# A hybrid decoder layer on eight cores: the folded attention weights woven into the first mixer tile

**Profile.** One profiled execution on the slowest core, in us unless ns is written; L12 is line 12 of the kernel. 1 busy time (PEld: TensorE's weight loads), 2 busy tenths in 40 slices (PEclk: granted clock), 3 DMA queues, 4 the chain that ended last, 5 costly groups with the idle time before them and its releaser, 6 DMA issues.

```text
span 1035.8 us, 17515 instructions; the slowest of 8 cores (1029.8 to 1035.8 us)
## 1 busy us (share of the span) xinstructions
PE 948.0 (92%) x4746; PEld 454.6 (44%) x4837; DVE 450.7 (44%) x720; ACT 393.3 (38%) x752; POOL 458.9 (44%) x462
## 2 busy tenths in 40 slices
PE   4788787888999988899999999999999999999995
PEld 1244543453454544444444444444444444444453
DVE  3668529434757758555553133222211111111446
ACT  2557334346355563745653112111111111111343
POOL 1636149156365964678812544232333333332210
PEclk9899899999999988899999999999999999999998
DMA  8999830281320032034009610009002200000224
GB/s 206 256 207 204 137 59 1 100 208 30 95 71 1 19 146 42 1 91 73 1 2 156 94 36 1 1 9 155 1 1 43 40 1 1 1 1 1 82 83 163
DMA packets 17318, 72.94 MB, mean 70 GB/s; under 512 B 2640, under 2 KB 4816, under 8 KB 13136
## 3 DMA queue, kind: packets, MB, share of 16 engines
q0 software_dynamic: 5184, 32.70, 18.9%
q1 hardware_dynamic: 12048, 39.13, 11.7%
HBM read 89.85 MB, written 14.68 MB: 101 GB/s over the span
## 4 chain that ended last, share of the span: by engine, by line
PE 75%; DVE 7%; ACT 6%; issue 5%; DMA 4%; POOL 2%; DVEq 0%; another core or an unknown queue 0%; ACTq 0%; SPq 0%; POOLq 0%
PE psum L372 29%; PE psum L761 20%; PE psum L717 4%; PE psum L621 4%; PE psum L611 3%; PE psum L387 2%; PE psum L533 2%; DMA sb_wreg<-w_out 2%; PE psum L484 2%; PE psum L361 2%; PE psum L426 1%; PE psum L813 1%; POOL sb_scr L1729 1%; DVE sb_scr L1269 1%; DMA sb_wreg<-w_in 1%
## 5 line engine op out<-in xcount | busy, mean ns | idle before, releaser
L372 PE MATMUL psum<-sb_scr,sb_wreg 128*128 128x512 bf16 x1234 | 290.8, 386 | 9.0 <-ACT sb_scr L1030 3.5
L1408 DVE TENSOR_TENSOR sb_xt<-sb_xt,psum 128x512 f32<-128x512 f32 x184 | 124.4, 686 | 321.2 <-PE psum L761 266.4
L1936 POOL TENSOR_TENSOR sb_scr<-sb_scr 128x512 bf16<-128x512 f32 x128 | 132.5, 1039 | 254.8 <-ACT sb_scr L1192 254.8
L1192 ACT ACTIVATE sb_scr<-psum 128x512 f32<-128x512 f32 x128 | 76.4, 597 | 348.6 <-PE psum L372 324.0
L372 PEld LDWEIGHTS psum<-sb_scr,sb_wreg 128*128 128x128 bf16 x1264 | 123.9, 99 | 158.7 <-issue 19.6
L761 PE MATMUL psum<-sb_scr,sb_wreg 128*128 128x512 bf16 x720 | 161.6, 379 | 1.0
L1238 DVE SCALAR_TENSOR_TENSOR sb_scr<-sb_xt,sb_gains,psum 128x512 bf16<-128x512 f32 x128 | 87.0, 741 | 70.5 <-ACT psum L852 70.5
L761 PEld LDWEIGHTS psum<-sb_scr,sb_wreg 128*128 128x128 bf16 x736 | 72.0, 98 | 87.3 <-issue 1.7
L1717 POOL TENSOR_TENSOR sb_scr<-sb_xt 128x512 bf16<-128x512 f32 (+1 forms) x72 | 77.2, 1098 | 47.0 <-PE psum L361 39.5
L387 PE MATMUL psum<-sb_wreg,sb_scr 128*128 128x512 bf16 x252 | 57.5, 379 | 4.1 <-ACT sb_scr L880 3.8
L621 PE MATMUL psum<-sb_wreg,sb_scr 128*128 128x512 bf16 x248 | 59.7, 389 | 0.9 <-issue 0.3
(11 more groups left out here) (155 smaller groups left out, 1138.4 us busy)
## 6 DMA issues: line engine op xcount, KB each, us to landing
sb_wreg<-w_ff POOLq DMA_DIRECT2D x12, 1024.0 KB, 13.6
sb_xt<-xp SPq DMA_DIRECT2D x16, 512.0 KB, 7.6
sb_xt<-x SPq DMA_DIRECT2D x16, 512.0 KB, 13.4
y<-sb_xt SPq DMA_DIRECT2D x16, 512.0 KB, 3.1
sb_scr<-w_ff POOLq DMA_DIRECT2D x4, 1024.0 KB, 20.5
sb_wreg<-w_in POOLq DMA_DIRECT2D x3, 1024.0 KB, 28.4
sb_wreg<-w_in POOLq DMA_DIRECT2D x4, 512.0 KB, 8.9
sb_wreg<-w_xk POOLq DMA_DIRECT2D x2, 1024.0 KB, 18.7
```

The costliest lines, as they stand in the source:

```text
L372: ins = pe.matmul(bank[b], w[:, kc, c0:c0 + 128], src[:, kc, :], start=(kc == 0), stop=(kc == 7))
L1192: a.activation(out=rtmp[i % 3], in_=bank[b], func=AF.Relu).then_inc(s_relu, 1)
L1408: v.tensor_tensor(x[:, dc, :], x[:, dc, :], bank[b], ALU.add).then_inc(s_res, 1)
L1936: p.tensor_tensor(uT[c % 2][:, fc, :], r, r, ALU.mult).then_inc(s_u, 1)
```

**Old kernel.**

| | us |
|---|---|
| median of 3 runs | 1040.38 (1038.97 to 1041.43) |
| profiled execution | 1037.37, span 1035.8 |
| TensorE busy | 948.0 (92% of the span) |
| GpSimd busy | 458.9 (44%) |
| VectorE busy | 450.7 (44%) |
| ScalarE busy | 393.3 (38%) |

**Task.**

```python
h = rmsnorm(x, norm_mix_g)
q_pre, f_pre, i_pre, g_pre, p = split(h @ w_in)          # 5 parts of 512
f = lb + (1 - lb) * sigmoid(f_pre); k = 1 - f; q = silu(q_pre)
o = gated_linear_recurrence(q, k, i_pre, log f)           # 4 heads, state 128x128
o_a = rmsnorm_per_head(o) * silu(g_pre)
o_b = multiscale_pool(p)                                  # windows 2, 4, 8, 16, then a map per group
x = x + concat(o_a, o_b) @ w_out
hq, hm = rmsnorm(x, norm_x_g), rmsnorm(mem, norm_mem_g)   # 256 memory tokens, 4 heads of 256
x = x + softmax((hq @ w_xq) @ (hm @ w_xk).T / 16) @ (hm @ w_xv) @ w_xo
x = x + square(relu(rmsnorm(x, norm_ffn_g) @ w_ff1)) @ w_ff2
return rmsnorm(x, final_norm_g)
```

**Modification.** The fold's products are split into `fold_A` and `fold_VO`, and one product (two halves) is issued behind each projection of the first mixer tile: A behind f and q, VO behind g and v. The order becomes f, q, g, v where it was f, v, q, g; the spilled A comes ahead of VO. ScalarE's and VectorE's evictions (`copy_stage`) are split in the same way. The sums, squares and norm of the second tile (m1) move to the prefix, behind the projections of the memory's values. The second pair of heads of the first tile (scan, extraction, subtraction, products) moves to the next tile, as tiles 1 and 2 already had it (`LATE`); on GpSimd the products of that pair follow behind the load of `w_out`, and one pooling window stands ahead of the next squares in place of two.

```diff
-LATE = (1, 2)
+LATE = (0, 1, 2)
...
-            return sqp[kc] if NI[n] <= NI["m0"] else sq[kc % 2]
+            return sqp[kc] if NI[n] <= NI["m1"] else sq[kc % 2]
...
-                    if nm == "xk":
-                        sums("m0", 2 * jp)
-                        sums("m0", 2 * jp + 1)
+                    n = "m0" if nm == "xk" else "m1"
+                    sums(n, 2 * jp)
+                    sums(n, 2 * jp + 1)
...
-            def fold_attention():
-                pe.wait_ge(s_kva, 4)
-                pe.wait_ge(s_kvd, 4)
+            def fold_A(dc):
+                if dc % 4 == 0:
+                    pe.wait_ge(s_kva, 4)
+                    pe.wait_ge(s_kvd, 4)
+                    pe.wait_ge(kv_in["xq"][dc // 4], 16)
+                for hp in range(2):
+                    b = take(("A", dc, hp), "P", ((s_kvd if hp else s_kva), 4 + dc + 1))
...
+            def fold_VO(i):
+                h, mc = divmod(i, 2)
                 for half in range(2):
                     pe.wait_ge(kv_in["xo"][half], 16)
...
+                    b = take(("VO", i, half), "P", ((s_kvd if half else s_kva), 12 + i + 1))
...
                 if i == 0:
                     for h in range(4):
                         f_proj(4, h, "P")
+                        fold_A(h)
+                    for h in range(4):
+                        head("q", h)
+                        fold_A(4 + h)
+                    for h in range(4):
+                        head("g", h)
+                        fold_VO(h)
                     for n in range(4):
                         v_proj(4, n, "P")
-                    for h in range(4):
-                        head("q", h)
-                        sums("m1", 2 * h)
-                        sums("m1", 2 * h + 1)
-                    for h in range(4):
-                        head("g", h)
+                        fold_VO(4 + n)
                     p_proj(1)
-                    fold_attention()
                     return
...
# ScalarE
+            rs("m1")
             copy_p(0, range(4))
-
             for h in range(4):
                 tanh_f(4, h)
+                copy_stage(h)
+            for h in range(4):
+                silu_q(0, h)
+                copy_stage(4 + h)
+            for h in range(4):
+                silu_g(0, h)
+                copy_stage(8 + h)
             ln_f(4, 0)
             copy_v(4, 0)
+            copy_stage(12, 13)
             exps(0, 0)
+            copy_v(4, 2)
+            copy_stage(14, 15)
             ln_f(4, 1)
-            copy_v(4, 2)
-            exps(0, 1)
-            rs("m1")
-            for h in range(4):
-                silu_q(0, h)
-            for h in range(4):
-                silu_g(0, h)
             copy_p(1, range(4))
-            copy_stage()
...
# VectorE
+            wait_full(("halo",))
+            norm("m1", xt[:, MSLOT[1]], hT[1])
...
+            copy_stage(*range(12))
             scan(0, 0)
             scan(0, 1)
+            copy_stage(12)
             extract(0, 0)
             sub(0, 0)
             copy_v(4, 1)
+            copy_stage(13)
+            mult_qe(0, 0)
+            mult_qe(0, 1)
             mult_ke(0, 0)
             mult_kx(0, 0)
-            scan(0, 2)
-            scan(0, 3)
+            copy_stage(14)
             copy_v(4, 3)
-            extract(0, 1)
-            sub(0, 1)
-            mult_ke(0, 1)
-            mult_kx(0, 1)
-            wait_full(("halo",))
-            norm("m1", xt[:, MSLOT[1]], hT[1])
-            for h in range(4):
-                mult_qe(0, h)
-            copy_stage()
+            copy_stage(15)
...
# GpSimd
             squares("m0", xt[:, MSLOT[0]], loaded(MSLOT[0], 2))
+            squares("m1", xt[:, MSLOT[1]], loaded(MSLOT[1], 2))
...
                 if i == 0:
-                    next_squares((0, 1))
-                    windows(0, (0, 1, 2))
-                    next_squares(range(2, 8))
-                    windows(0, (3,))
+                    windows(0, (0, 1, 2, 3))
                 elif i == 1:
-                    kd_of(0, 1)
-                    decayed_q(0, 1)
                     wait_full(("VO", 7, 1))
...
-                    windows(1, (0, 1))
+                    kd_of(0, 1)
+                    decayed_q(0, 1)
+                    windows(1, (0,))
                     next_squares(range(8))
-                    windows(1, (2, 3))
+                    windows(1, (1, 2, 3))
```

More of the change, by code:

```diff
@@ L496, in pe_prog @@
             prefix_states(3, 1)
-            def fold_attention():
-                pe.wait_ge(s_kva, 4)
-                pe.wait_ge(s_kvd, 4)
+            def fold_A(dc):
[5 more added lines that the diff above has]
+                    b = take(("A", dc, hp), "P", ((s_kvd if hp else s_kva), 4 + dc + 1))
+                    for hh in range(2):
+                        for e in range(2):
+                            j = 4 * hp + 2 * hh + e
+                            ins = pe.matmul(bank[b][:, 256 * hh:256 * hh + 256],
+                                            xq_w[dc // 4][:, j, 128 * (dc % 4):128 * (dc % 4) + 128], kT[:, j, :],
+                                            start=(e == 0), stop=(e == 1))
+                    ins.then_inc(full[b], 1)
@@ L525, in p_proj @@
+                    for e in range(2):
+                        ins = pe.matmul(bank[b], vT[:, 2 * h + e, 128 * mc:128 * mc + 128], xo_w[half][:, 2 * h + e, :],
+                                        start=(e == 0), stop=(e == 1))
+                    ins.then_inc(full[b], 1)
             def p_proj(m):
@@ L952, in act_prog, with copy_stage @@
             kdT_copy(3, 1)
-            def copy_stage():
-                for i in range(16):
+            def copy_stage(*units):
+                for i in units:
                     if i >= 4:
                         a.wait_ge(st_out[i // 2 % 2], 16 * (i // 4))
-                    b = wait_full(("VO", i, 0) if i < 8 else ("A", i - 8, 0))
+                    b = wait_full(("A", i, 0) if i < 8 else ("VO", i - 8, 0))
                     a.activation(out=stage[i // 2 % 2][:, i % 2, 0:512], in_=bank[b], func=AF.Copy,
-                                 scale=1.0 if i < 8 else 1.0 / 16).then_inc(s_kva, 1)
+                                 scale=1.0 / 16 if i < 8 else 1.0).then_inc(s_kva, 1)
             def scale_pool():
@@ L1341, in dve_prog, with copy_stage @@
             steps(3)
-            def copy_stage():
-                for i in range(16):
+            wait_full(("halo",))
+            norm("m1", xt[:, MSLOT[1]], hT[1])
+            def copy_stage(*units):
+                for i in units:
                     if i >= 4:
                         v.wait_ge(st_out[i // 2 % 2], 16 * (i // 4))
-                    b = wait_full(("VO", i, 1) if i < 8 else ("A", i - 8, 1))
-                    v.tensor_scalar(stage[i // 2 % 2][:, i % 2, 512:1024], bank[b], 1.0 if i < 8 else 1.0 / 16, 0.0, ALU.mult,
+                    b = wait_full(("A", i, 1) if i < 8 else ("VO", i - 8, 1))
+                    v.tensor_scalar(stage[i // 2 % 2][:, i % 2, 512:1024], bank[b], 1.0 / 16 if i < 8 else 1.0, 0.0, ALU.mult,
                                     ALU.add).then_inc(s_kvd, 1)
@@ L1710, in squares @@
                     if n in SQ4:
[L1711 to L1714, removed]
+                        p.wait_ge(s_sum, i - 3)
+                    elif NI[n] > NI["m1"]:
+                        p.wait_ge(s_sum, i - 1)
                     else:
@@ L1985, in sp_prog @@
                 s.wait_ge(s_kvd, 4 + 2 * i + 2)
-                dst = vo_d if i < 4 else a_d
+                dst = a_d if i < 4 else vo_d
                 s.dma_start(out=dst[:, 2048 * (i % 4):2048 * (i % 4) + 2048],
```

**Predicted.** TensorE, running thinly, was taken as the bound where the change acts. The first tile takes 48.4 + 6.5 = 55 us for 67.5, less 1.7 in the prefix: 10.8 gained, so 1030.4 us, 8 in 10 between 1026.5 and 1034.5.

**Effect.** Run time went down by 1.0%.

The median is 1029.39 us against 1039.89 for the kernel before (the three runs of its table and a fourth), 10.5 us less; the ratio is 0.9897, 95% interval 0.9877 to 0.9916. The profiled execution after took 1029.18 us, its slowest core 1027.6. The profiled execution of before, 1037.37 us, lay 2.5 us under that median, so that the two traces together show 8.2 us of the 10.5. (Executions that were disturbed on one die count in the medians but are left out of every ratio.)

A forecast was written before the change was run, and what follows sets the result against it.

The forecast's parts named there:

- The waits that the change was to remove: First mixer tile, TensorE: 17 of 67.5 us are waits and a slow stretch; the change removes most of these.
- The items that it names: First tile waits: squares 2.8, silu 3.5, fold evictions and spills 2.5 and 1.2; 16 matmuls in 6.4 for 3.5 us.
- The price in the prefix: Prefix: the second tile's norm and 8 sums move there, where VectorE stands idle, adding 1.7 us on the path.
- The new waits at the tile's end: End of first tile: TensorE waits 2.4 and 3.7 us because VectorE does other work ahead of its value copy and evictions.
- worst case: First tile's end: new waits drop TensorE to 0.4 us a matmul instead of 0.22; chance of slower 0.03.
- The second pair in the next tile: Next tile: the pair lands on a VectorE that waits there; late squares on GpSimd may cost 1 us.
- two steps that promised too much: First tile with prefix: 10.8 us gained; next tile: late squares on GpSimd may cost 1 us.
- The feared case: Pooling projection and next tile's first 50 matmuls run slow, some 15 us, giving 1044 us; chance of slower 0.03.

**Why the prediction was right, and where its steps missed.**

**The main cause: the fold's 16 products, laid one behind each projection, hide their evictions and spills, and fill the time in which TensorE waited.** With the weaving alone, norm and second pair left in the first tile, the kernel took 0.9876 of the time before (0.9855 to 0.9897). "Alone" takes in the new order of the projections, of the spills and of GpSimd's work in the next tile, which no run separates from it. With the norm in the prefix alone the kernel took 1.0002 (0.9973 to 1.0030). The whole change took 0.9897: 1029.39 us, against 1030.4 forecast in a range from 1026.5 to 1034.5.

With norm and second pair moved and no weaving it took 1.0009, but not because the two moves do nothing: the first tile, with the end of the prefix, was 6.4 us shorter, where the whole change made it 9.0 shorter. The next tile was 11.2 us longer, as its masked scores waited 12.7 us on the slowest core for the fold's last spill, which was issued within a microsecond of two loads of `w_out`, 1 MB each. That the loads held the spill up is read from the trace and not tested. So weaving is enough for the gain; that nothing else would have done is not shown.

**The waits that the change was to remove.** The prediction counted 17 us of waits and slow matmuls in the first tile's 67.5 and had most of them go; the trace after shows 56.8 us for the tile, with fifteen of sixteen units of projection and product following each other without a wait, 2.6 us apart as forecast. That mechanism was right. The items that it names add up to 12.9 us, though; four waits of 0.23 to 1.09 us on the same core make 2.7 more. It had the 2.8 us for squares go by the norm's move, and the 3.5 us for the silu by the norm's and the late pair's. As a pair these moves do remove both waits, as the kernel without weaving shows; the norm's move by itself does not pay, as TensorE then waited 2.0 us for a bank and 4.1 us for the silu and the time did not move beyond its interval. And neither is needed: woven alone, with the sums still in the tile, there was no wait for squares and none for the silu. For the squares two things changed. A unit of projection, product and sums lasts 3.0 us instead of 2.2, and GpSimd made them faster (before, then woven alone):

```profile
161.18 9.37 POOL L1717 TENSOR_TENSOR sb_scr<-sb_xt 128x512 bf16<-128x512 f32 x6 [0.26 <-PE psum L361]
...
163.24 2.04 POOL L1730 TENSOR_TENSOR sb_scr<-sb_xt 128x512 bf16<-128x512 f32 x2 [0.99 <-PE psum L361]
```

That is 1.56 and 1.02 us a square. VectorE was busy for 8.5 us of the 9.3 in the first case and for 1.8 of the 8.1 us around the other squares; that this is the reason is not tested.

**The price in the prefix.** Forecast: 1.7 us for 8 sums. Measured between the two transposes that enclose them: 7.4 us before (124.45 to 131.88) and 9.2 after (124.66 to 133.82). Right. It bought nothing that the times show: woven alone, with the sums in the tile, the kernel took 0.9876, and with norm and sums in the prefix and the pair kept 0.9868, with intervals that overlap.

**The new waits at the tile's end.** Forecast: 2.4 us before the last value projection and 3.7 before the pooling projection, for work that VectorE does ahead of its evictions (6.1 us, which the sum takes as 6.5). Measured: 0.42 and 4.27 us. Together 4.7 for 6.1; but the term that was missing is the clock: behind the longer wait the 24 matmuls took 8.12 us instead of 5.34, at a granted clock of 0.83 in the window around them:

```profile
185.00:205.00 20.00, 14.87 (x56) 5.74 (x54) 13.18 (x18) 7.14 (x12) 8.16 (x5) 0.83 0.61 148
```

The same had followed the 3.5 us wait before, where 16 matmuls took 6.36 us, and the forecast used that only for its worst case. So 7.5 us stood there for 6.1, and the tile took 56.8 us for 55. With the last evictions put first, the wait fell to 1.16 us, the 24 matmuls to 5.34, and the kernel took 1025.38 us. VectorE's order is what makes this wait: a bank filled by 186.2 us was evicted at 191.34, behind four products whose scores TensorE works on only in the next tile. The Trainium skill, page "TensorE: Matmul & The Clock Gate", section "Architectural detail: the array is 16× 32×32, not 1× 128×128", calls ScalarE and VectorE strict FIFO; the trace agrees. Of the clock, the first 13 matmuls behind the 4.27 us wait took 5.7 us, about 0.43 us each, at a granted clock of 0.50 (1.2 GHz), and those behind them followed at 0.216 us, at 1.00 (2.4 GHz). The Trainium skill, page "TensorE: Matmul & The Clock Gate", section "What's actually happening", gives 1.2 GHz to an idle array and 2.4 to a busy one; the two rates here agree with these two levels.

**The second pair in the next tile.** Forecast: it lands on a VectorE that waits, with perhaps 1 us for squares. VectorE did take it without delay, but GpSimd did not: its products of that pair and one window stand ahead of the third tile's squares. TensorE waited 1.8 us for them and the tile took 68.2 us for 65.6, 2.6 more, on the median core. With the pair kept in the first tile, where VectorE sat idle for 10 us ahead of the next masked scores, the second took 65.7 us on all cores. This step was mis-sized by 1.6 us, and the move itself was not needed.

**Why the total still came out.** In the profiled executions the median core gained 9.0 us between the transposes behind the memory's keys and those of the first tile's recurrence (89.9 to 80.9, forecast 10.8) and lost 2.6 in the next tile (forecast 1), 6.3 us in all. The slowest cores differ by 8.2, of which 1.8 stand in the third tile, where the slowest core of before had a granted clock of 0.91 for 20 us. The medians of the runs differ by 10.5. So two steps that promised too much met a kernel before whose other executions were slower than the profiled one; the closeness of 1030.4 to 1029.39 is partly luck. A part of that rest may be the clock: in 15 later executions of the kernel before the eight cores' mean granted clock was 0.9704 where it was 0.9721 in the profiled one, by an estimate in proportion some 1.8 us of 1036; after, it was 0.9718. In the first tile the cores of one execution of before lay 5.5 us apart (88.1 to 93.6), after 1.9 (80.7 to 82.7), and the slowest of eight sets the time. Which of its stretches cost the kernel before these 2 us or so in its other executions is open.

**The feared case**, 15 us of slow matmuls behind the new wait, did not come: the slow rate lasted for 13 of the 24 matmuls and ended by itself.

**What to carry to other kernels.**

A run of short products whose results must all be evicted and spilled can be laid between long products that need little eviction, one behind each: here that alone was worth 1.2%. Moving one wait out of the same stretch gave nothing, because the next waits took its place; moving two made the stretch 6.4 us shorter, and the next one lost 11.2 us to a spill that met a load. So read the stretch behind the change as well before calling a part of it useless. When an in-order engine serves both evictions and other work, put the evictions that free a bank first; a wait of 4.3 us on TensorE cost 2.8 us more in slow matmuls behind it here. Before work is deferred to a later stage, look at every engine that has a share in it, not only at the one that is idle there.

**What was not expected of the hardware.**

The cores of one execution, with the same program, differ by 6 us before (1029.8 to 1035.8) and by 3.5 after (1024.1 to 1027.6), and in the first tile this goes only in part with the clock: before, the four cores with a granted clock of 0.66 or 0.67 from 176 to 186 us took 89.0 to 93.6 us, the other four, with 0.83 to 0.90, 88.1 to 90.5. Taking the 4.3 us wait away did not give back all of its clock loss: five cores lost 1.7 us in the tile behind it, after waits of only 1.1 and 0.6 us that cost the other three nothing more. And a spill of 512 KB, which after the change landed in at most 5.2 us, took 16.6 us where it was issued, 0.4 us behind the second of two 1 MB loads, into 20 us of DMA engines that were busy throughout.
